# An encoder trunk on one core: four table sums move from GpSimd to VectorE, and the key normalisation moves ahead of two Fourier sums

## The chip, the core and the metric

The kernel runs on one core of one Trainium2 chip. A core has five engines that each work through their own list of instructions and wait for each other by semaphores: TensorE (PE, matrix products into PSUM), VectorE (DVE), ScalarE (ACT), GpSimd (POOL) and SyncE (SP, which here only starts transfers). The metric is the device time of one execution in microseconds; lower is better. Before the change it is 3718.52 us, the median of three runs (3718.04 to 3718.94).

## The reference, cut to what matters

```python
D_MODEL, SEQ, DEPTH = 1024, 512, 2
for l in range(DEPTH):
    h = x @ w_in[l]
    xf, q, k, v, g_f, g_a = jnp.split(h, SPLITS, axis=-1)
    y_f = fourier_mix(xf) @ w_branch_fourier[l]          # real part of a 2-D DFT
    q = apply_axial_rope(rms_norm(q.reshape(b, s, 8, 64), q_norm_g[l]), cos, sin)
    k = apply_axial_rope(rms_norm(k.reshape(b, s, 2, 64), k_norm_g[l]), cos, sin)
    y_a = block_attention(q, k, v) @ w_branch_attn[l]
    mixed = sigmoid(g_f + b_gate[l, 0]) * y_f + sigmoid(g_a + b_gate[l, 1]) * y_a
    x = layer_norm(DEEPNORM_ALPHA * x + mixed @ w_out[l], ln1_g[l], ln1_b[l])
    y_p = peer_ffn(x, ...)     # 128^2 experts, 8 heads, 16 picked per head
    x = layer_norm(DEEPNORM_ALPHA * x + y_p, ln2_g[l], ln2_b[l])

def peer_ffn(...):             # the part that fills most of the time
    # gate: softmax over the 16 best of the product keys; u, v: rows of two tables
    act = gelu(einsum('thkd,td->thk', u_tab[eidx], xc))
    return einsum('thk,thkd->td', gate * act, v_tab[eidx])
```

The kernel doesn't gather rows. It multiplies the whole tables `u_tab` and `v_tab` (16,384 rows each) with all 512 tokens and weighs the result with a dense matrix of gates that is zero where an expert was not picked.

## The kernel before, in words

Weights arrive as pieces of 128x2048 float32. To keep float32 accuracy at a fast matmul type, every operand is split into a high part (rounded) and a low part (what is left), and every product is three matmuls: high by high, high by low, low by high (`product`, L1561 to L1563). The high part of a piece is `part_h`, the low part `part_l`.

Each of the two layers passes through these stages: projections and the Fourier branch, attention (with the gate projections as filler products between its steps), the output projection and a layer norm, the search of the product keys with the first part of the `u` table beside it, then groups of 512 experts (`EG` = 18 of them in a plain form), and then `SG` = 12 groups in which the product with `v_tab` is made with seven half-size products instead of eight (Strassen's scheme), the "seven groups", L1446 on for DVE and L1969 on for PE. The work of one core is written out by hand per engine; the order of the code is the order of the instructions, and each wait names a semaphore and a count.

In a seven group, PE does the following: two chunks of `up` for the next group's activations (24 matmuls each), the products P1, P2, P3, P5 (12 matmuls each), two more chunks of `up`, and the products P4, P7, P6. A product Pi waits for its low part (`v_low`) and, since two pairs of PSUM banks take turns, for the addition of the product two before it (`seven_added`): P3 can't start before P1 has been added up on DVE. ScalarE makes the high parts of the table blocks and the activations (gelu) of each chunk of `up`. GpSimd makes all low parts in the group (4 for `u`, 7 for `v`) and the four sums of table blocks (`table_sum`, L559) from which P5, P7, P6 and P4 are built. VectorE gates the activations (`gate_cross`, `gate_chunk`), forms the sums of the activations (`sums`), their low parts (`raw_lows`, `sum_lows`) and adds the products up (`add_seven`, L1443).

The other place the change touches is the Fourier branch and the norm of the keys. PE makes the position DFT for four groups; for each group ScalarE copies the sine half out of PSUM (`sines`, L653) and DVE combines it with the cosine half into `yf` (L1129 to L1131, then `y_summed`). PE then does ten filler products, and waits for all four `y_summed` and for `q_low` before it turns the query heads (L1741). The keys are normalised (`gained(1)` and `norm_heads`, L1049 to L1064 and L991 to L995), where ScalarE computes the square root (`root`, L607), then rotated (L1076 to L1095), split (L1140) and turned by PE.

Of the kernel before, what the change touches and what calls it, by code (L numbers as in the profile page):

```python
# [118 lines left out]
def build(nc, x, stream, keys, ln0, ln1, ln2, qk_gain, gate_bias, consts, out):  # L119
    ctx = ExitStack()  # L120
    with ctx:
# [376 lines left out]
        def _(pool):  # L498
# [44 lines left out]
            def seven_lows(l, k):  # L543
# [10 lines left out]

                def table_sum(n, lows, out, left, right):
                    pool.wait_ge(v_low.sem, v_low.at(l, 7 * k + lows))
                    if n > 1:
                        pool.wait_ge(t_added.sem, t_added.at(l, 4 * k + n - 1))
                    nc.gpsimd.tensor_tensor(block_of(*out), block_of(*left), block_of(*right),  # L559
                                            ALU.subtract).then_inc(t_added.sem, 1)  # L560

                b11, b12, b21, b22 = (0, 0), (0, 1), (1, 0), (1, 1)
                pool.sem_inc(went_on, 1)
                up_lows(0)
                down_low(P1)
                down_low(P2)
                pool.wait_ge(v_landed[1].sem, v_landed[1].at(l, 16 * k + 16))
                table_sum(1, P1 + 1, b11, b12, b11)
                table_sum(2, P1 + 1, b12, b22, b12)
                down_low(P3)  # L570
                down_low(P5)
                up_lows(1)
                table_sum(3, P3 + 1, b22, b22, b11)
                table_sum(4, P3 + 1, b21, b22, b21)
                for i in (P4, P7, P6):
# [27 lines left out]
        def _(act):  # L603
# [16 lines left out]
            with act.Fori(0, DEPTH) as l:  # L620
# [20 lines left out]
                for g in range(GROUPS):  # L641
                    act.wait_ge(chan_done.sem, chan_done.at(l, g + 2))
                    nc.scalar.copy(Zh[:, g, :, :].rearrange("p a c -> p (a c)"), bank[CHAN_BANK[g + 1]][:]
                                   ).then_inc(chan_high.sem, 1)
                for g in range(GROUPS):
                    if g == GROUPS // 2:
                        act.wait_ge(q_roped.sem, q_roped.at(l, 1))
                        for h in range(2):
                            nc.scalar.copy(q_split[:, 2 * h:2 * h + 2, :, 0, :],
                                           qkv[:, 2 * h:2 * h + 2, 0:S].rearrange("p t (h d) -> p t h d", d=HD)  # L650
                                           ).then_inc(q_high.sem, 1)
                    act.wait_ge(*y_ready(l, g))
                    nc.scalar.copy(sines[:, g, :], bank[SIN_BANK[g]][:, 0:HALF]).then_inc(sines_copied.sem, 1)  # L653
# [18 lines left out]
                for i in range(HEADS):  # L672
                    if i == HEADS // 2:
                        root(root_in.at(l, 2), slice(TB * HEADS, TB * NORMED))
                    stack_copy(i)
# [308 lines left out]
        def _(dve):  # L984
# [54 lines left out]
            with dve.Fori(0, DEPTH) as l:  # L1039
# [78 lines left out]
                for g in range(GROUPS):  # L1118
                    if g == GROUPS // 2:
                        for h in range(2):  # L1120
                            dve.wait_ge(q_high.sem, q_high.at(l, h + 1))
                            nc.vector.tensor_tensor(q_split[:, 2 * h:2 * h + 2, :, 1, :],
                                                    qkv[:, 2 * h:2 * h + 2, 0:S].rearrange("p t (h d) -> p t h d", d=HD),
                                                    q_split[:, 2 * h:2 * h + 2, :, 0, :].bitcast(F32),
                                                    ALU.subtract).then_inc(q_low.sem, 1)
                    dve.wait_ge(*y_ready(l, g))
                    dve.wait_ge(sines_copied.sem, sines_copied.at(l, g + 1))
# [3 lines left out]
                    nc.vector.tensor_copy(yf[:, g, HALF:HALF + 1], yc[:, HALF:HALF + 1]).then_inc(y_summed.sem, 1)  # L1131
                gained(1)
                dve.wait_ge(kv_copied.sem, kv_copied.at(l, 2))
                norm_heads(HEADS, NORMED, TB * HEADS, k_turn, root_out.at(l, 2))
                rope_straight(HEADS, NORMED, TB * HEADS, 1, k_turn)
# [311 lines left out]
                def seven_group(k, par, last):  # L1447

                    next_par = 1 - par
                    sum_lows(k, par, 1)  # L1450
                    if last:
                        gate_chunk(k + 1, 0)
                    else:
                        gate_cross(k + 1, next_par, 0)
                    gate_chunk(k + 1, 1)
                    dve.wait_ge(acc_zero.sem, acc_zero.at(l, 1))
                    add_seven(k, par, P1)
                    if not last:
                        sums(k + 1, next_par, 0)
                    add_seven(k, par, P2)  # L1460
                    if last:
                        end_lows(0, 0)
                    else:
                        raw_lows(k + 1, next_par, 0)
                    add_seven(k, par, P3)
                    add_seven(k, par, P5)
                    if not last:
                        sum_lows(k + 1, next_par, 0)
                    if last:
                        gate_chunk(k + 1, 2)  # L1470
# [636 lines left out]
```

## Time and profile before

| quantity | value |
|---|---|
| median of three runs | 3718.52 us |
| the profiled execution's own time | 3718.94 us |
| its span in the profile | 3716.7 us |
| PE busy | 3671.4 us, 99% |
| DVE busy | 2526.1 us, 68% |
| POOL busy | 2498.0 us, 67% |
| ACT busy | 1150.8 us, 31% |
| mean granted TensorE clock | 0.998 |

The profiled execution took 2.2 us more than its span, for what lies around the first and last instruction. "Busy" of PE overlaps: a matmul of 512 columns is shown with some 0.39 us, but the next begins 0.23 us after it. Where PE stops, this shows in the distance between two starts. In a row of the trace, the arrow at the end names what ended the engine's idle time before it; POOL rows grow longer when POOL has to wait within an instruction, and the same holds for DVE.

### The profile page before, as it was taken

To read this page: it belongs to the slowest core of one execution; us is meant where nothing else is said; L and a number is where in the kernel's file an instruction comes from. 1 tells how busy PE (TensorE), PEld (TensorE's weight loads), DVE (VectorE), ACT (ScalarE), POOL (GpSimd) and SP (SyncE) were. 2 spreads that over 40 slices of the span, in tenths; PEclk is the share of its full clock that TensorE was granted. 3 is DMA by queue.
4 is the path that set the end of the run, shared out by engine and by line. 5 is a ranking of instruction groups with operands and counts; after the bars stand their busy time and mean duration, and the time that the engine had idled before them with its cause. 6 is when DMAs were issued, how large, how long until landed. Compare 5 with 4: busy or idle time off the path is not lost.

```text
span 3716.7 us, 53645 instructions
## 1 busy us (share of the span) xinstructions
PE 3671.4 (99%) x18336; PEld 3032.3 (82%) x18336; DVE 2526.1 (68%) x4281; ACT 1150.8 (31%) x1725; POOL 2498.0 (67%) x1124
## 2 busy tenths in 40 slices
PE   8999999999999999999999999999999999999998
PEld 7778888888888888888887788888888888888886
DVE  7545999994777555555675469999857775555546
ACT  1651134541111134444125412344511111444431
POOL 6445554336777699999764455543377776999995
PEclk9999999999999999999999999999999999999999
DMA  4122245886545433333221223368865553334332
GB/s 154 69 69 103 103 144 176 244 247 247 206 183 192 158 125 113 130 148 117 91 104 69 80 92 113 139 192 243 245 244 191 195 200 136 114 133 148 113 124 79
DMA packets 230084, 555.03 MB, mean 149 GB/s; under 512 B 10048, under 2 KB 141376, under 8 KB 181440
## 3 DMA queue, kind: packets, MB, share of 16 engines
q1 hardware_dynamic: 47968, 337.14, 25.6%
q10 hardware_dynamic: 181984, 216.17, 17.3%
q8 instruction: 78, 1.28, 0.1%
q14 instruction: 54, 0.44, 0.0%
HBM read 446.32 MB, written 106.95 MB: 149 GB/s over the span
## 4 chain that ended last, share of the span: by engine, by line
PE 94%; DVE 3%; POOL 2%; issue 1%; ACT 0%; DMA 0%; POOLq 0%; DVEq 0%; ACTq 0%
PE bank L1561 29%; PE bank L1562 29%; PE bank L1563 29%; PE bank L1890 2%; PE bank L1891 2%; POOL part_l L506 1%; PE bank L1687 1%; PE bank L1850 1%; PE bank L1675 1%; POOL part_h L518 1%; DVE X L1013 1%; DVE X L1015 1%; PE bank L1666 0%; PE bank L1667 0%; DVE stats L999 0%
## 5 line engine op out<-in xcount | busy, mean ns | idle before, releaser
L506 POOL TENSOR_TENSOR part_l<-landing,part_h 128x1024 fp32r<-128x1024 f32 x536 | 1414.6, 2646 | 531.4 <-ACT part_h L766 454.7
L1561 PE MATMUL bank<-XTh,part_h 128*128 128x512 f32 (+1 forms) x2688 | 1047.4, 390 | 5.3 <-ACT Gf L661 2.9
L1563 PE MATMUL bank<-XTh,part_l 128*128 128x512 f32 (+1 forms) x2688 | 1034.1, 385 | 0.0
L1562 PE MATMUL bank<-XTl,part_h 128*128 128x512 f32 (+1 forms) x2688 | 1034.0, 385 | 0.0
L518 POOL TENSOR_SCALAR part_h<-landing 128x1024 fp32r<-128x1024 f32 x316 | 418.1, 1323 | 598.1 <-PE bank L1563 456.5
L1561 PEld LDWEIGHTS bank<-XTh,part_h 128*128 128x128 f32 x2688 | 505.2, 188 | 104.1 <-ACT Gf L661 3.8
L1563 PEld LDWEIGHTS bank<-XTh,part_l 128*128 128x128 f32 x2688 | 505.1, 188 | 101.6
L1562 PEld LDWEIGHTS bank<-XTl,part_h 128*128 128x128 f32 x2688 | 505.6, 188 | 95.5
L552 POOL TENSOR_TENSOR part_l<-vraw,part_h 128x1024 fp32r<-128x1024 f32 x168 | 420.4, 2529 | 42.7 <-ACT part_h L897 42.7
L1561 PE MATMUL bank<-part_h,Wh 128*128 128x512 f32 x1152 | 448.1, 389 | 0.0
L1562 PE MATMUL bank<-part_l,Wh 128*128 128x512 f32 x1152 | 448.1, 389 | 0.0
L1563 PE MATMUL bank<-part_h,Wl 128*128 128x512 f32 x1152 | 448.1, 389 | 0.0
L1337 DVE TENSOR_TENSOR bank<-acts_in,gate 128x512 f32<-128x512 f32 x144 | 302.2, 2144 | 66.0 <-DMA acts_in<-early_acts 58.6
L1358 DVE TENSOR_TENSOR X<-X,bank 128x512 f32<-128x512 f32 x288 | 184.1, 681 | 209.9 <-PE bank L1563 209.9
L846 ACT CAST Wh<-bank 128x512 fp32r<-128x512 f32 x144 | 84.4, 588 | 657.6 <-DVE bank L1337 649.1
L1562 PEld LDWEIGHTS bank<-part_l,Wh 128*128 128x128 f32 x1152 | 216.2, 188 | 45.2
L1563 PEld LDWEIGHTS bank<-part_h,Wl 128*128 128x128 f32 x1152 | 216.2, 188 | 44.8
L1561 PEld LDWEIGHTS bank<-part_h,Wh 128*128 128x128 f32 x1152 | 216.2, 188 | 44.7
L897 ACT CAST part_h<-vraw 128x1024 fp32r<-128x1024 f32 x168 | 170.9, 1044 | 248.4 <-POOL vraw L559 198.5
L755 ACT ACTIVATE early<-bank 128x512 f32<-128x512 f32 x144 | 86.3, 599 | 367.8 <-PE bank L1563 327.1
L1380 DVE TENSOR_TENSOR bank<-bank,gate 128x512 f32<-128x512 f32 x64 | 69.2, 1084 | 188.0 <-ACT bank L870 188.0
L559 POOL TENSOR_TENSOR vraw<-vraw,vraw 128x1024 f32<-128x1024 f32 x72 | 192.0, 2666 | 3.4
(214 smaller groups left out, 5904.0 us busy)
## 6 DMA issues: line engine op xcount, KB each, us to landing
landing<-stream SPq DMA_DIRECT2D x268, 1024.0 KB, 4.8
dense_gates<-spill ACTq DMA_DIRECT2D x32, 2048.0 KB, 9.3
gate<-dense_gates ACTq DMA_DIRECT2D x64, 1024.0 KB, 5.1
vraw<-stream SPq DMA_DIRECT2D x48, 1024.0 KB, 5.1
early_acts<-early ACTq DMA_DIRECT2D x144, 256.0 KB, 2.5
acts_in<-early_acts ACTq DMA_DIRECT2D x36, 1024.0 KB, 7.5
LNP<-ln ACTq DMA_DIRECT2D x4, 1024.0 KB, 5.9
X<-x SPq DMA_DIRECT2D x4, 512.0 KB, 7.3
```

The lines of the kernel that those rows point to most:

```text
L506: nc.gpsimd.tensor_tensor(halves(part_l[s], h), halves(landing[s], h), halves(part_h[s], h).bitcast(F32), ALU.subtract).then_inc(split.sem, 1)
L518: nc.gpsimd.tensor_scalar(halves(part_h[s], h), halves(landing[s], h), 1.0, 0.0, ALU.mult, ALU.add).then_inc(high_part.sem, 1)
L552: nc.gpsimd.tensor_tensor(unit(part_l, i), block_of(*UNIT_BLOCK[i]), unit(part_h, i).bitcast(F32), ALU.subtract).then_inc(v_low.sem, 1)
L559: nc.gpsimd.tensor_tensor(block_of(*out), block_of(*left), block_of(*right), ALU.subtract).then_inc(t_added.sem, 1)
L755: nc.scalar.activation(early[:, slot, :], bank[slot][:], ACT.Gelu).then_inc(early_out.sem, 1)
L846: nc.scalar.copy(Wh[:, par, c, :], bank[first_bank + c][:]).then_inc(w_high.sem, 1)
L897: nc.scalar.copy(unit(part_h, i), block_of(*UNIT_BLOCK[i])).then_inc(v_high.sem, 1)
L1337: nc.vector.tensor_tensor(w, acts_in[par][:, c, :], gate[par][:, :, c], ALU.mult).then_inc(w_full.sem, 1)
L1358: ins = nc.vector.tensor_tensor(xs, xs, new, ALU.add)
L1561: nc.tensor.matmul(dst, sth, mvh, start=first, stop=False)
L1562: nc.tensor.matmul(dst, sth, mvl, start=False, stop=False)
L1563: return nc.tensor.matmul(dst, stl, mvh, start=False, stop=last)
```

## The change

The four table sums of each seven group leave GpSimd and are done by VectorE, in the same form (two inputs in SBUF, 128x1024, result in place). Within a group the order on VectorE also changes: sums 1 and 2 come behind `sum_lows`, sum 3 between `gate_cross` and `gate_chunk` 1, sum 4 behind the addition of P3; `sums` now comes ahead of the addition of P1, `raw_lows` ahead of that of P2, and `sum_lows` ahead of that of P3. In the Fourier branch ScalarE copies the high part of the queries ahead of all four `sines`, the square root for the keys comes between the second and third, and VectorE does `gained(1)` and the norm of the keys between the second and third `yf`.

```diff
@@ GpSimd, seven_lows
-                def table_sum(n, lows, out, left, right):
-                    pool.wait_ge(v_low.sem, v_low.at(l, 7 * k + lows))
-                    if n > 1:
-                        pool.wait_ge(t_added.sem, t_added.at(l, 4 * k + n - 1))
-                    nc.gpsimd.tensor_tensor(block_of(*out), block_of(*left), block_of(*right),
-                                            ALU.subtract).then_inc(t_added.sem, 1)
...
                 up_lows(0)
-                down_low(P1)
-                down_low(P2)
-                pool.wait_ge(v_landed[1].sem, v_landed[1].at(l, 16 * k + 16))
-                table_sum(1, P1 + 1, b11, b12, b11)
-                table_sum(2, P1 + 1, b12, b22, b12)
-                down_low(P3)
-                down_low(P5)
+                for i in (P1, P2, P3, P5):
+                    down_low(i)
                 up_lows(1)
-                table_sum(3, P3 + 1, b22, b22, b11)
-                table_sum(4, P3 + 1, b21, b22, b21)
                 for i in (P4, P7, P6):
                     down_low(i)
@@ ScalarE, the Fourier branch
+                act.wait_ge(q_roped.sem, q_roped.at(l, 1))
+                for h in range(2):
+                    nc.scalar.copy(q_split[:, 2 * h:2 * h + 2, :, 0, :], ...).then_inc(q_high.sem, 1)
                 for g in range(GROUPS):
                     if g == GROUPS // 2:
-                        act.wait_ge(q_roped.sem, q_roped.at(l, 1))
-                        for h in range(2):
-                            nc.scalar.copy(q_split[:, 2 * h:2 * h + 2, :, 0, :], ...).then_inc(q_high.sem, 1)
+                        root(root_in.at(l, 2), slice(TB * HEADS, TB * NORMED))
                     act.wait_ge(*y_ready(l, g))
                     nc.scalar.copy(sines[:, g, :], bank[SIN_BANK[g]][:, 0:HALF]).then_inc(sines_copied.sem, 1)
...
                 for i in range(HEADS):
-                    if i == HEADS // 2:
-                        root(root_in.at(l, 2), slice(TB * HEADS, TB * NORMED))
                     stack_copy(i)
@@ VectorE, the Fourier branch (inside "if g == GROUPS // 2", behind the low part of the queries)
+                        gained(1)
+                        dve.wait_ge(kv_copied.sem, kv_copied.at(l, 2))
+                        norm_heads(HEADS, NORMED, TB * HEADS, k_turn, root_out.at(l, 2))
...
-                gained(1)
-                dve.wait_ge(kv_copied.sem, kv_copied.at(l, 2))
-                norm_heads(HEADS, NORMED, TB * HEADS, k_turn, root_out.at(l, 2))
@@ VectorE, seven_group
+                    def table_sum(n, out, left, right):
+                        nc.vector.tensor_tensor(block_of(*out), block_of(*left), block_of(*right),
+                                                ALU.subtract).then_inc(t_added.sem, 1)
...
                     sum_lows(k, par, 1)
+                    dve.wait_ge(v_landed[1].sem, v_landed[1].at(l, 16 * k + 16))
+                    dve.wait_ge(v_low.sem, v_low.at(l, 7 * k + (P1 + 1)))
+                    table_sum(1, b11, b12, b11)
+                    dve.wait_ge(t_added.sem, t_added.at(l, 4 * k + 1))
+                    table_sum(2, b12, b22, b12)
                     if last:
                         gate_chunk(k + 1, 0)
                     else:
                         gate_cross(k + 1, next_par, 0)
+                    dve.wait_ge(v_low.sem, v_low.at(l, 7 * k + (P3 + 1)))
+                    dve.wait_ge(t_added.sem, t_added.at(l, 4 * k + 2))
+                    table_sum(3, b22, b22, b11)
                     gate_chunk(k + 1, 1)
+                    if not last:
+                        sums(k + 1, next_par, 0)
                     dve.wait_ge(acc_zero.sem, acc_zero.at(l, 1))
                     add_seven(k, par, P1)
-                    if not last:
-                        sums(k + 1, next_par, 0)
-                    add_seven(k, par, P2)
                     if last:
                         end_lows(0, 0)
                     else:
                         raw_lows(k + 1, next_par, 0)
-                    add_seven(k, par, P3)
-                    add_seven(k, par, P5)
+                    add_seven(k, par, P2)
                     if not last:
                         sum_lows(k + 1, next_par, 0)
+                    add_seven(k, par, P3)
+                    dve.wait_ge(t_added.sem, t_added.at(l, 4 * k + 3))
+                    table_sum(4, b21, b22, b21)
+                    add_seven(k, par, P5)
```

On VectorE, in a seven group of the kernel before, from the low part of the activation sums (L1420) to the addition of P1 (L1443, into `acc_100`):

```order
L1420 TENSOR_TENSOR sum_l_108<-sum_of_110,sum_h_106 128x4x256
L1386 REGISTER_ALU
L1387 REGISTER_ALU
L1389 TENSOR_TENSOR sum_of_111<-bank,gate_123 128x256
L1390 TENSOR_TENSOR bank<-bank,gate_123 128x256
L1391 REGISTER_ALU
L1392 TENSOR_TENSOR sum_of_111<-bank,sum_of_111 128x256
L1379 REGISTER_ALU
L1380 TENSOR_TENSOR bank<-bank,gate_123 128x512
L1435 ISA
L1436 REGISTER_ALU
L1443 TENSOR_TENSOR acc_100<-acc_100,bank 128x512 x2
```

The same stretch on VectorE now; `vraw_98` and `vraw_99` are the two table pieces, and the lines are those of the changed kernel (1404 for 1420, 1373 to 1376 for 1389 to 1392, 1364 for 1380, 1427 for 1443; rows of register work left out):

```order
L1404 TENSOR_TENSOR sum_l_108<-sum_of_110,sum_h_106 128x4x256
...
L1434 TENSOR_TENSOR vraw_98<-vraw_99,vraw_98 128x2x512
...
L1434 TENSOR_TENSOR vraw_99<-vraw_99 128x2x512
...
L1373 TENSOR_TENSOR sum_of_111<-bank,gate_123 128x256
L1374 TENSOR_TENSOR bank<-bank,gate_123 128x256
...
L1376 TENSOR_TENSOR sum_of_111<-bank,sum_of_111 128x256
...
L1434 TENSOR_TENSOR vraw_99<-vraw_99,vraw_98 128x2x512
...
L1364 TENSOR_TENSOR bank<-bank,gate_123 128x512
...
L1385 TENSOR_TENSOR sum_of_111<-sum_of_111,bank 128x256
...
L1387 TENSOR_TENSOR sum_of_111<-sum_of_111,bank 128x256
...
L1389 TENSOR_TENSOR sum_of_111<-bank,sum_of_111 128x256
...
L1427 TENSOR_TENSOR acc_100<-acc_100,bank 128x512 x2
```

Three table sums (L1434) and the three activation sums (L1385 to L1389) now stand ahead of the addition of P1.

On ScalarE, in the Fourier branch of the kernel before, from the first `sines` to the first stacked query head (L649 is the high part of the queries, L661 the first gate, L667 the copy of a stacked head; the square root of the keys, L607, comes behind four of these with a table load of its own):

```order
L653 COPY sines<-bank 128x256
L652 REGISTER_ALU
L653 COPY sines<-bank 128x256
L647 REGISTER_ALU
L649 CAST q_split<-qkv 128x16x64 x2
L652 REGISTER_ALU
L653 COPY sines<-bank 128x256
...
L661 ACT_TABLE_LOAD
L661 ACTIVATE Gf<-bank,GB 128x512
...
L607 ACT_TABLE_LOAD
L607 ACTIVATE rs<-rs 128x8
```

The same on ScalarE now (L632 for L649, L639 for L653, L592 for L607, L647 for L661):

```order
L632 CAST q_split<-qkv 128x16x64 x2
L638 ISA
L639 COPY sines<-bank 128x256
L638 REGISTER_ALU
L639 COPY sines<-bank 128x256
L591 REGISTER_ALU
L592 ACTIVATE rs<-rs 128x8
L638 REGISTER_ALU
L639 COPY sines<-bank 128x256
...
L647 ACT_TABLE_LOAD
L647 ACTIVATE Gf<-bank,GB 128x512
```

The square root of the keys now stands ahead of the third `sines`, without a table load of its own.

## Rows read from the trace of the kernel before

**Rows 1.** The page, part 1: busy time and share of the span.

```profile
PE 3671.4 (99%) x18336; PEld 3032.3 (82%) x18336; DVE 2526.1 (68%) x4281; ACT 1150.8 (31%) x1725; POOL 2498.0 (67%) x1124
```

**Rows 2.** Waits of PE: us in total, times, longest.

```profile
PE bank L1561 <- ACT Gf L661: 2.9, 2, 1.4
PE bank L1741 <- DVE k_split L1140: 1.3, 2, 0.7
```

**Rows 3.** Timeline (start, length, engine), PE, a seven group: P3's first matmul.

```profile
1480.42 0.39 PE L1561 MATMUL bank<-part_h,sum_h 128*128 128x512 f32 x1
```

**Rows 4.** Timeline, DVE, the same seven group.

```profile
1465.50 1.22 DVE L1420 TENSOR_TENSOR sum_l<-sum_of,sum_h 128x1024 fp32r<-128x1024 f32 x1
1470.35 0.62 DVE L1389 TENSOR_TENSOR sum_of<-bank,gate 128x256 f32<-128x256 f32 x1 [3.63 <-ACT bank L870]
...
1475.79 1.10 DVE L1380 TENSOR_TENSOR bank<-bank,gate 128x512 f32<-128x512 f32 x1 [3.83 <-ACT bank L870]
1477.90 1.28 DVE L1443 TENSOR_TENSOR acc<-acc,bank 128x512 f32<-128x512 f32 x2 [1.00 <-PE bank L1563]
...
1480.00 0.42 DVE L1405 TENSOR_TENSOR sum_of<-bank,sum_of 128x256 f32<-128x256 f32 x1
```

**Rows 5.** Timeline, POOL, the same seven group.

```profile
1465.70 5.63 POOL L552 TENSOR_TENSOR part_l<-vraw,part_h 128x1024 fp32r<-128x1024 f32 x2 [0.59 <-ACT part_h L897]
1471.29 2.39 POOL L559 TENSOR_TENSOR vraw<-vraw,vraw 128x1024 f32<-128x1024 f32 x1
...
1476.17 4.77 POOL L552 TENSOR_TENSOR part_l<-vraw,part_h 128x1024 fp32r<-128x1024 f32 x2
```

**Rows 6.** Timeline, ACT, the same seven group.

```profile
1470.23 1.04 ACT L897 CAST part_h<-vraw 128x1024 fp32r<-128x1024 f32 x1
...
1475.67 1.04 ACT L897 CAST part_h<-vraw 128x1024 fp32r<-128x1024 f32 x1
```

**Rows 7.** Timeline, DVE and POOL, behind the last seven group.

```profile
1794.44 3.24 POOL L506 TENSOR_TENSOR part_l<-landing,part_h 128x1024 fp32r<-128x1024 f32 x1
1795.35 3.41 DVE L1491 TENSOR_TENSOR acc<-acc,acc 128x1024 f32<-128x1024 f32 x1
1797.64 2.03 POOL L518 TENSOR_SCALAR part_h<-landing 128x1024 fp32r<-128x1024 f32 x1
```

**Rows 8.** Timeline, DVE, Fourier branch of layer 0.

```profile
87.06 0.41 DVE L1129 TENSOR_TENSOR yf<-bank,sines 128x256 f32<-128x256 f32 x1
...
87.79 0.41 DVE L1129 TENSOR_TENSOR yf<-bank,sines 128x256 f32<-128x256 f32 x1
...
88.51 2.34 DVE L1122 TENSOR_TENSOR q_split<-qkv,q_split 128x1024 fp32r<-128x1024 f32 x2
...
92.57 0.41 DVE L1049 TENSOR_TENSOR tables<-C,QKG 128x256 f32<-128x256 f32 x1
...
99.34 0.20 DVE L991 RECIPROCAL rs<-rs 128x8 f32<-128x8 f32 x1
```

**Rows 9.** Timeline, POOL, the same stretch.

```profile
91.51 1.06 POOL L518 TENSOR_SCALAR part_h<-landing 128x1024 fp32r<-128x1024 f32 x1 [6.52 <-issue]
```

**Rows 10.** Timeline, ACT, the same stretch.

```profile
87.25 2.00 ACT L649 CAST q_split<-qkv 128x1024 fp32r<-128x1024 f32 x2
...
101.99 0.21 ACT L607 ACTIVATE rs<-rs 128x8 f32<-128x8 f32 x1
...
113.26 1.28 ACT L661 ACT_TABLE_LOAD   x1
```

**Rows 11.** Timeline, PE: the turning of the queries begins; the layer boundary.

```profile
97.99 0.38 PE L1741 MATMUL bank<-C,q_split 128*128 128x128 f32 x2
...
1863.63 0.79 PE L1561 MATMUL bank<-part_h,XTh 128*128 128x512 f32 x1 [3.15 <-issue]
```

**Rows 12.** Windows: busy (instructions) of PE, PEld, DVE, ACT, POOL; PEclk; DMA, GB/s.

```profile
1863.00:1869.90 6.90, 6.26 (x15) 4.92 (x16) 6.35 (x15) 0.20 (x1) 5.43 (x3) 0.51 0.40 154
1869.90:1876.80 6.90, 6.90 (x32) 5.70 (x31) 4.74 (x4) 0.00 (x0) 0.00 (x0) 1.00 0.38 146
```

More of the change, by code:

```diff
@@ L553, in down_low @@
                                             ALU.subtract).then_inc(v_low.sem, 1)
-                def table_sum(n, lows, out, left, right):
-                    pool.wait_ge(v_low.sem, v_low.at(l, 7 * k + lows))
-                    if n > 1:
-                        pool.wait_ge(t_added.sem, t_added.at(l, 4 * k + n - 1))
-                    nc.gpsimd.tensor_tensor(block_of(*out), block_of(*left), block_of(*right),
-                                            ALU.subtract).then_inc(t_added.sem, 1)
-                b11, b12, b21, b22 = (0, 0), (0, 1), (1, 0), (1, 1)
                 pool.sem_inc(went_on, 1)
                 up_lows(0)
-                down_low(P1)
-                down_low(P2)
-                pool.wait_ge(v_landed[1].sem, v_landed[1].at(l, 16 * k + 16))
-                table_sum(1, P1 + 1, b11, b12, b11)
-                table_sum(2, P1 + 1, b12, b22, b12)
-                down_low(P3)
-                down_low(P5)
+                for i in (P1, P2, P3, P5):
+                    down_low(i)
                 up_lows(1)
-                table_sum(3, P3 + 1, b22, b22, b11)
-                table_sum(4, P3 + 1, b21, b22, b21)
                 for i in (P4, P7, P6):
@@ L644, in _ @@
                                    ).then_inc(chan_high.sem, 1)
+                act.wait_ge(q_roped.sem, q_roped.at(l, 1))
+                for h in range(2):
+                    nc.scalar.copy(q_split[:, 2 * h:2 * h + 2, :, 0, :],
+                                   qkv[:, 2 * h:2 * h + 2, 0:S].rearrange("p t (h d) -> p t h d", d=HD)
+                                   ).then_inc(q_high.sem, 1)
                 for g in range(GROUPS):
                     if g == GROUPS // 2:
-                        act.wait_ge(q_roped.sem, q_roped.at(l, 1))
-                        for h in range(2):
-                            nc.scalar.copy(q_split[:, 2 * h:2 * h + 2, :, 0, :],
-                                           qkv[:, 2 * h:2 * h + 2, 0:S].rearrange("p t (h d) -> p t h d", d=HD)
-                                           ).then_inc(q_high.sem, 1)
+                        root(root_in.at(l, 2), slice(TB * HEADS, TB * NORMED))
                     act.wait_ge(*y_ready(l, g))
@@ L1447, in seven_group @@
                 def seven_group(k, par, last):
+                    def table_sum(n, out, left, right):
+                        nc.vector.tensor_tensor(block_of(*out), block_of(*left), block_of(*right),
+                                                ALU.subtract).then_inc(t_added.sem, 1)
                     next_par = 1 - par
+                    b11, b12, b21, b22 = (0, 0), (0, 1), (1, 0), (1, 1)
                     sum_lows(k, par, 1)
+                    dve.wait_ge(v_landed[1].sem, v_landed[1].at(l, 16 * k + 16))
[3 more added lines that the diff above has]
+                    table_sum(2, b12, b22, b12)
                     if last:
```

## The prediction

> **What bounds the kernel now.** I read four views. First the page's busy times: PE is busy for 99% of the span [rows 1], so only time in which PE stands still or works more slowly can move the end. Second the waits of PE: the longest of those inside the program are small, 2.9 us in two waits for a gate and 1.3 us in two for the low part of the keys [rows 2]. Hence little can be won: whatever the change does for POOL (67% busy) or DVE, it can give back only those few microseconds, and everything else it does is cost. Third the timeline of one seven group, for PE, DVE, POOL and ACT [rows 3 to 6]; there are 12 such groups in each of the 2 layers, 24 in all. In it the reader is to see that PE starts P3 at 1480.42 [rows 3] straight behind P2, and that DVE had P1 added up by 1477.90 + 1.28 = 1479.18 [rows 4]. So DVE is early by 1480.42 - 1479.18 = 1.24 us there; that is the whole cover of what is put ahead of this addition. Fourth the timeline of the Fourier branch [rows 8 to 11], where PE begins to turn the queries at 97.99 [rows 11], right behind its fillers.
>
> **What a table sum costs on DVE.** The trace has none, but its nearest row is L1420: two inputs in SBUF, the same 1024 elements, 1.22 us [rows 4]. That is its length alone. The same view shows a second thing: POOL's two low parts that began at 1465.70, 0.2 us behind it, took 5.63 us [rows 5], where the two at 1476.17 took 4.77. POOL was held up while DVE worked. Behind the last group both engines are in this state without a pause [rows 7]: POOL's L506 takes 3.24 instead of 2.39 (half of 4.77), DVE's L1491 takes 3.41 instead of 1.22, and POOL's next, L518, 2.03 instead of the 1.06 of rows 9. The lengths fit only if each waits for the whole instruction of the other, in turn: DVE's L1491, issued right behind another one, let POOL's waiting L506 go first and lost 3.41 - 1.22 = 2.2 us. So I price a table sum at 1.22 us, plus what is left of POOL's instruction when it is issued, up to 2.2 us more. Bounds for one: 1.22 and 3.4 us.
>
> The Trainium skill, "Advanced Engine Details and Errata", section VectorE Performance Modes, says that GpSimd and VectorE instructions that use both SBUF ports for one tensor block each other, and "VectorE: DVE Perf Modes" ("Why `tensor_tensor` can't do 2×_2P or 4×") that a tensor_tensor never works in such a mode; by these two alone the table sums would pass POOL freely. "SBUF — State Buffer" (SBUF: two separate sides) adds that two SBUF inputs are enough for the lock. The trace decides for the second: L1420 and L1491 are tensor_tensor, and were held and did hold.
>
> **The seven groups, step by step** (times of the group in rows 3 to 6). POOL's low part of P1 ends at about 1468.95 (the first of the two in 5.63 us, the second taking 2.39), and P2's starts at once. Table sum 1 waits for P1's low part, so it finds POOL in P2's, until about 1471.2, and runs to 1472.4. P3's high part is ready at 1470.23 + 1.04 = 1471.27 [rows 6], so POOL has issued P3's low part meanwhile (no table sums stand ahead of it any more) and gets in next, until 1474.65. Table sum 2 waits for sum 1's signal, loses that turn, and ends at 1475.9. `gate_cross`, which ran at 1470.35 [rows 4], begins only now; its first instruction takes 0.62 and the two others as much or little less, so it ends at 1477.5. Sum 3 would be next; but ACT made P5's high part at 1475.67 to 1476.71 [rows 6], and POOL went into its low part at once, until 1479.0. Sum 3: 1479.0 to 1480.2. `gate_chunk` 1.10 [rows 4]: 1481.3. The three activation sums, 0.42 each with 0.03 between [rows 4]: 1482.7. The addition of P1, 1.28: 1484.0. PE wanted it at 1480.42, so it stops for 3.6 us.
>
> What is queued behind is late too, but covered: the addition of P2 is needed 12 matmuls (2.6 us at the 6.9 / 32 of rows 12) after P3 starts, and comes some 2.3 us after that of P1; sum 4 and P4's high part then have the 10.9 us of two chunks of `up`. Each next group starts from PE's own P6, so the stop repeats and doesn't grow. The last group of a layer has a plain gate of 1.1 us in place of `gate_cross` (1.6) and no activation sums (1.3) in this place: some 3.6 - 1.3 = 2.3 us. Sum: 22 x 3.6 + 2 x 2.3 = 83.8 us. Bounds for a regular group: nothing, if DVE's 3 x 1.22 us slip in while it would idle (the idle of 3.63 and 3.83 us in rows 4 would hold them); and 3.6 + 2.2 = 5.8 us if one more turn is lost.
>
> POOL gets 4 x 2.39 = 9.6 us of free time per group; nothing on PE waits for it there, so this gives nothing.
>
> **The Fourier branch.** ACT's `q_split` copies, 2.00 us from 87.25 [rows 10], now come ahead of `sines`: the first `sines` ends at 89.6 instead of 85.1, and DVE's first two `yf` (0.73 us apart [rows 8]) end at 91.05, just when PE's fillers want them: no loss. DVE's two low parts of the queries (2.34 us alone) follow; POOL's L518 of 91.51 [rows 9] gets between them, 1.0 us more: 94.4. Then the norm of the keys. Before, from L1049 at 92.57 to the end of L991 at 99.54 it took 6.97 us [rows 8], beside the same POOL instructions: 101.3. The square root 0.21 and two hand-overs, three small instructions of 0.17: 102.2. Two `yf`: 103.7. PE wanted to turn the queries at 97.99, and waits for all four `yf`: a stop of 5.8 us with the hand-over. Bounds: 1.7 us if POOL's work never meets DVE's (some 2.6 us for the norm in place of 6.97), 8.5 us if each of its short instructions loses a turn.
>
> Gains against it: the keys' norm is done early, so the wait for their low part goes (0.65 us per layer, half of 1.3), and so does most of that for the gate (2.9 / 2 = 1.45), since its table load of 1.28 us at 113.26 [rows 10] was needed only because the keys' square root had loaded another table in between; counted with the pipeline's refill, 2.1 us. Net 3.7 us per layer, 7.4 us in all. If this cover were gone (the gates late for another reason), 11.6 us.
>
> **The clock.** After PE stood still for 3.15 us at the layer boundary [rows 11], the granted clock read 0.51 for 6.9 us, its 1.2 GHz level, and PE made 15 matmuls there against 32 in the 6.9 us after it at 1.00, 2.4 GHz [rows 12]; the row behind begins with PE running, so I count 15 matmuls lost less the 0.6 us of the stop: 3.2 us. The two stops in the Fourier branch are longer (5.8 us): I take the fall in both, 6.4 us. The 24 stops of 3.6 us are barely longer than the one that cost the clock. One case is thin evidence; I take 2 in 3, so 16 x 3.2 = 51 us, with 0 and 24 x 3.2 = 77 us as bounds.
>
> **Sum**, against the profiled execution's own 3718.9 us (0.4 over the median of the three runs): 3718.9 + 83.8 + 7.4 + 6.4 + 51 = 3867.5; less the 0.4, about 3867 us, 4.0% slower.
>
> **Rivals.**
> 1. The stops come, but the clock holds in the groups: 3718.5 + 83.8 + 7.4 + 6.4 = 3816 us. For it: one fall behind one stop is all there is to go by, and here PE works at full speed between the stops. Against it: these stops are longer than that one.
> 2. DVE keeps its turn: sum 2 goes right behind sum 1 (1473.7), `gate_cross` ends at 1475.3, sum 3 waits for P3's low part (1476.1), ends at 1477.3, and P1 is added up by 1481.1: 0.65 us per group, 16 us in all, too short for the clock: 3718.5 + 16 + 7.4 + 6.4 = 3748 us. Rows 7 speak against it.
> 3. Not slower: POOL doesn't hold DVE on these sums. Sum 1 would end at 1470.3, sum 2 at 1471.5, sum 3, waiting for P3's low part (1473.7), at 1475.0, P1's addition at 1479.6, 0.8 us before PE wants it. It decides whether this addition ends before 1480.4. Then the groups cost nothing, the Fourier branch 1.7 - 2.1 = -0.4 us a layer: 3718 us, at best 3714 with both waits of PE gone. By the first two pages above this would be the outcome; rows 4, 5 and 7 show the hold.
> 4. The clock falls in every group: 3867 + 26 = 3893 us.
>
> **How the numbers follow.** The forecast (3.6 us a group, clock falling in a good part of them, 3835 to 3880) 45%; rival 4 and up to 3905, 15%; rival 1 and few falls, 3795 to 3835, 21%; rival 2, 11%; rival 3, 5%; over 3905, 3%. The range 3795 to 3905 holds 81%. A change under 0.2% (7.4 us) can't be told from none here. Of rival 3 I give 1 in 100 to faster by more than that (rows 2 leave it nearly no room) and 4 to the same; with 2 more for short stops and a mild Fourier branch: faster 0.01, same 0.06, slower 0.93.
>
> **What would show each step.** In the profile after: PE idle before P3's first matmul, 3.6 us in each group, put down to DVE's addition (L1427); each group 3.6 us longer; L1434 on DVE at 3.4 us in its longest rows and never overlapping a low part of POOL; P5's low part ahead of sum 3. PE idle 5.8 us before the queries are turned, and no idle before the keys. PEclk near 0.5 for some 7 us behind each stop. I am wrong if P1 is added up before PE wants it, if L1434 stays at 1.22 us beside a busy POOL, or if the clock never falls.

## The result, and the profile after

The changed kernel takes 3816.86 us (median of 4 runs, 3814.53 to 3822.85) against 3718.28 us before (3717.81 to 3718.94): 2.7% slower, ratio 1.0267, 95% interval 1.025 to 1.0285. The range of 3795 to 3905 us holds it; the forecast of 3867 us does not meet it. It fell into the band of rival 1, whose sum was 3816 us. The profiled execution took 3824.81 us with a span of 3823.0 us.

The page of the kernel after, busy times (to set beside [rows 1]) and two of its costliest groups (line, engine, operation, tiles, shapes, count; then busy us and mean ns, and the idle time before them):

```profile
PE 3697.9 (97%) x18336; PEld 3045.7 (80%) x18336; DVE 2794.2 (73%) x4377; ACT 1146.7 (30%) x1721; POOL 2297.4 (60%) x1028
...
L1560 PE MATMUL bank<-part_h,sum_h 128*128 128x512 f32 x384 | 159.0, 414 | 72.4 <-DVE acc L1427 72.4
...
L1434 DVE TENSOR_TENSOR vraw<-vraw,vraw 128x1024 f32<-128x1024 f32 x72 | 177.9, 2471 | 50.3 <-POOL part_l L552 50.3
```

PE is no longer busy without a break (97% for 99%), and 96 instructions have gone from POOL to DVE. The new group L1434 holds 72 of the 96 table sums: they average 2.47 us where L1420, an instruction of the same size, took 1.22 [rows 4]. Sum 2 of each group has another form (`vraw<-vraw`) and stands in a group of its own; it takes 3.30 us in all 24, so the 96 average 2.68 us.

Waits of PE after (total us, times, longest), to set beside [rows 2]; both waits shown there are gone, and two new ones head the list:

```profile
PE bank L1560 <- DVE acc L1427: 72.4, 22, 3.3
PE bank L1740 <- DVE yf L1118: 12.5, 2, 6.2
```

A regular group, which answers to [rows 3 to 6], 1452 to 1467 us: DVE, from the first table sum to the addition of P1.

```profile
1452.41 3.40 DVE L1434 TENSOR_TENSOR vraw<-vraw,vraw 128x1024 f32<-128x1024 f32 x1 [2.28 <-POOL part_l L552]
1455.86 3.30 DVE L1434 TENSOR_TENSOR vraw<-vraw 128x1024 f32<-128x1024 f32 x1
1459.08 0.60 DVE L1373 TENSOR_TENSOR sum_of<-bank,gate 128x256 f32<-128x256 f32 x1
...
1460.59 3.10 DVE L1434 TENSOR_TENSOR vraw<-vraw,vraw 128x1024 f32<-128x1024 f32 x1
1463.62 1.06 DVE L1364 TENSOR_TENSOR bank<-bank,gate 128x512 f32<-128x512 f32 x1
...
1465.96 1.27 DVE L1427 TENSOR_TENSOR acc<-acc,bank 128x512 f32<-128x512 f32 x2
```

POOL in the same stretch:

```profile
1449.06 9.01 POOL L552 TENSOR_TENSOR part_l<-vraw,part_h 128x1024 fp32r<-128x1024 f32 x3 [0.53 <-ACT part_h L881]
1460.20 2.40 POOL L552 TENSOR_TENSOR part_l<-vraw,part_h 128x1024 fp32r<-128x1024 f32 x1 [2.13 <-ACT part_h L881]
```

PE, the last matmul of P2 and the first of P3:

```profile
1463.61 0.39 PE L1562 MATMUL bank<-part_h,raw_l 128*128 128x512 f32 x1
1467.29 0.50 PE L1560 MATMUL bank<-part_h,sum_h 128*128 128x512 f32 x1 [3.29 <-DVE acc L1427]
```

The reader is to see three sums of 3.40, 3.30 and 3.10 us where 1.22 us is the length of one alone: 2.2, 2.1 and 1.9 us of them are lost turns. POOL's low parts fit between them: P5's began at 1460.20, as DVE went into the last piece of `gate_cross`, and sum 3 of 1460.59 ended only behind it. P1 is added up at 1465.96 + 1.27 = 1467.23. PE starts 1467.29 - 1463.61 = 3.68 us after its last matmul, where 0.23 us is the pace, so the stop is 3.45 us.

The Fourier branch of layer 0, which answers to [rows 8]: DVE, the norm of the keys between the two pairs of `yf`.

```profile
91.21 3.20 DVE L1106 TENSOR_TENSOR q_split<-qkv,q_split 128x1024 fp32r<-128x1024 f32 x2
94.33 2.61 DVE L1033 TENSOR_TENSOR tables<-C,QKG 128x256 f32<-128x256 f32 x1
...
98.11 2.83 DVE L1044 TENSOR_TENSOR k_turn<-qkv 128x512 f32<-128x512 f32 x1
...
101.91 0.20 DVE L975 RECIPROCAL rs<-rs 128x8 f32<-128x8 f32 x1
...
103.16 0.42 DVE L1116 TENSOR_TENSOR yf<-bank,sines 128x256 f32<-128x256 f32 x1 [0.21 <-DVE rs L979]
```

PE there, to set beside [rows 11]:

```profile
98.14 0.39 PE L1562 MATMUL bank<-XTh,part_l 128*128 128x512 f32 x1
...
104.77 3.67 PE L1740 MATMUL bank<-C,q_split 128*128 128x128 f32 x16 [6.23 <-DVE yf L1118]
```

From start to start that is 6.63 us, a stop of 6.4 us. The last `yf` ended at 104.70.

Because both kernels issue the same 18336 matmuls in the same order, the distance from each start to the next can be compared one by one. That gives a full account of the 106.1 us from first to last matmul between the two profiled executions:

| where | us |
|---|---|
| 22 stops before P3, 3.45 each | 76.0 |
| slower first matmuls behind these stops, 0.14 each | 3.1 |
| clock falls in the groups | 15.7 |
| Fourier branch, layer 0 and layer 1 | 7.2 + 5.8 |
| layer boundary (clock low for 3.4 us, not 6.9) | -1.8 |

(The 0.14 us, and with it the split of the second and third line, is from two experiments below in which the clock never fell: 3.0 and 3.1 us beside their 22 stops.) In runs near the median 8 us of this are missing, and they are runs with a mean granted clock of 0.994 or 0.995 where the profiled one has 0.992: the falls are what varies.

Windows of the kernel after (length; busy and count of PE, PEld, DVE, ACT, POOL; PEclk; DMA, GB/s), behind two of the stops, to set beside [rows 12]:

```profile
1329.00:1332.50 3.50, 3.50 (x11) 2.71 (x10) 3.50 (x3) 0.58 (x1) 2.38 (x1) 0.51 0.02 5
1332.50:1340.00 7.50, 7.50 (x34) 6.19 (x33) 4.23 (x6) 2.00 (x2) 3.39 (x2) 1.00 0.40 141
...
1373.50:1380.30 6.80, 6.23 (x15) 4.94 (x16) 6.34 (x8) 2.10 (x3) 2.37 (x1) 0.50 0.14 28
```

The first fall is over after 3.4 us, with 11 matmuls made, and so costs half as much as that of [rows 12]; the second is of its kind. Of the 22 stops 13 cost no clock at all, 8 cost it for 3.4 us and one for 6.8 us.

### The profile page after: what moved, and what is told of

It is laid out like the page before. It is cut to its first block, busy times and chain, and to the rows that moved or that the text cites. A ratio compares the mean times of both kernels' runs of the same rounds, so it can differ in the third digit from the quotient of the medians.

```text
span 3823.0 us, 53665 instructions
## 1 busy us (share of the span) xinstructions
PE 3697.9 (97%) x18336; PEld 3045.7 (80%) x18336; DVE 2794.2 (73%) x4377; ACT 1146.7 (30%) x1721; POOL 2297.4 (60%) x1028
## 4 chain that ended last, share of the span: by engine, by line
PE 68%; POOL 15%; issue 13%; DVE 4%; ACT 0%; POOLq 0%; DMA 0%; DVEq 0%; ACTq 0%
PE bank L1560 20%; PE bank L1561 20%; PE bank L1562 20%; POOL part_l L552 7%; POOL part_l L506 7%; PE bank L1889 2%; PE bank L1890 2%; PE bank L1686 1%; PE bank L1849 1%; PE bank L1674 1%; POOL part_h L518 1%; DVE X L997 1%; DVE X L999 1%; PE bank L1665 0%; PE bank L1666 0%
## 5 line engine op out<-in xcount | busy, mean ns | idle before, releaser
L506 POOL TENSOR_TENSOR part_l<-landing,part_h 128x1024 fp32r<-128x1024 f32 x536 | 1435.9, 2684 | 683.5 <-ACT part_h L750 454.1
L552 POOL TENSOR_TENSOR part_l<-vraw,part_h 128x1024 fp32r<-128x1024 f32 x168 | 444.8, 2662 | 186.3 <-ACT part_h L881 185.7
L1560 PE MATMUL bank<-part_h,sum_h 128*128 128x512 f32 x384 | 159.0, 414 | 72.4 <-DVE acc L1427 72.4
L1434 DVE TENSOR_TENSOR vraw<-vraw,vraw 128x1024 f32<-128x1024 f32 x72 | 177.9, 2471 | 50.3 <-POOL part_l L552 50.3
L854 ACT ACTIVATE bank<-bank 128x512 f32<-128x512 f32 x112 | 65.2, 582 | 438.6 <-PE bank L1562 438.6
```

The lines of the kernel that those rows point to most:

```text
L506: nc.gpsimd.tensor_tensor(halves(part_l[s], h), halves(landing[s], h), halves(part_h[s], h).bitcast(F32), ALU.subtract).then_inc(split.sem, 1)
L552: nc.gpsimd.tensor_tensor(unit(part_l, i), block_of(*UNIT_BLOCK[i]), unit(part_h, i).bitcast(F32), ALU.subtract).then_inc(v_low.sem, 1)
L1434: nc.vector.tensor_tensor(block_of(*out), block_of(*left), block_of(*right), ALU.subtract).then_inc(t_added.sem, 1)
L1560: nc.tensor.matmul(dst, sth, mvh, start=first, stop=False)
```

## The experiments

Kernels of one part each come first, then those that test the mechanism. The times of the kernel before beside them were 3718.18, 3717.89 and 3717.51 us.

**1. The groups alone, the keys alone.** `sevens_only` is the changed kernel with the Fourier branch of before; `keys_only` is the kernel before with only the Fourier branch changed.

> Only the seven groups are changed; the Fourier branch and the keys stay as before. If the two parts add up, PE stops 3.45 us before P3 in 22 groups, 76 us, and the clock falls behind some of them, 10 to 16 us: 3804 us (3798 to 3812). If the parts need each other (the late Fourier branch shifts the later stages), it comes out elsewhere by more than 5 us.

> Only the Fourier branch and the keys are changed; the seven groups stay as before. By the reading of the changed kernel's profile PE stops 6.4 us before the queries are turned in each layer, wins back about 2.2 us of the two waits behind, and pays 1.5 to 3 us for the clock: 3718 + 13 = 3731 us (3728 to 3734). Rival: the stop only takes the place of waits that came later anyway, and the part costs nothing or gains up to 4 us: 3714 to 3718 us.

Measured: `sevens_only` 3804.04 us (3796.51 to 3810.24), ratio 1.0226 (1.021 to 1.0241); `keys_only` 3730.42 us (3728.88 to 3731.26), ratio 1.0032 (1.002 to 1.0044). Waits of PE in `sevens_only`:

```profile
PE bank L1561 <- DVE acc L1428: 72.4, 22, 3.3
```

and in `keys_only`:

```profile
PE bank L1740 <- DVE yf L1133: 12.5, 2, 6.3
```

Each part brings its own stop, unchanged, and the two add up: 85.9 + 12.2 = 98.1 us against 98.6 us for both. In `sevens_only` the clock fell behind 7 of the 22 stops.

**2. The same sums, later.** `sums_spread` is `sevens_only` with one sum instead of three ahead of P1's addition. DVE and POOL do the same work as in `sevens_only`, and only the places on DVE differ:

```diff
                     table_sum(1, b11, b12, b11)
-                    dve.wait_ge(t_added.sem, t_added.at(l, 4 * k + 1))
-                    table_sum(2, b12, b22, b12)
...
-                    table_sum(3, b22, b22, b11)
                     gate_chunk(k + 1, 1)
-                    if not last:
-                        sums(k + 1, next_par, 0)
...
                     add_seven(k, par, P1)
+                    if not last:
+                        sums(k + 1, next_par, 0)
+                    add_seven(k, par, P2)
...
+                    table_sum(2, b12, b22, b12)
...
+                    table_sum(3, b22, b22, b11)
                     add_seven(k, par, P3)
...
                     table_sum(4, b21, b22, b21)
```

> Seven groups only, table sums still on VectorE, but only sum 1 ahead of P1's addition; the activation sums behind it again, sums 2 and 3 behind the addition of P2, sum 4 behind that of P3. If the cost is the place (work and lost turns ahead of P1's addition), no stop is left and the time is that of the kernel before: 3718 us (3717 to 3722). Rival: VectorE loses turns wherever the sums stand, and other additions or the low parts of P4, P7, P6 are late: stops of 1 us or more per group, 3740 us or more.

Measured: 3718.0 us (3716.92 to 3718.95), ratio 1.0 (0.999 to 1.0009), and no stop before P3. The group of the sums, by line, in `sums_spread`:

```profile
L1435 DVE TENSOR_TENSOR vraw<-vraw,vraw 128x1024 f32<-128x1024 f32 x72 | 181.4, 2519 | 51.1 <-POOL part_l L552 50.3
```

and sums 1 to 3 in one of its groups, sum 1 ahead of the addition that PE waits for (L1428) and two behind it:

```profile
1428.15 3.41 DVE L1435 TENSOR_TENSOR vraw<-vraw,vraw 128x1024 f32<-128x1024 f32 x1 [2.28 <-POOL part_l L552]
...
1437.05 1.29 DVE L1428 TENSOR_TENSOR acc<-acc,bank 128x512 f32<-128x512 f32 x2 [1.02 <-PE bank L1563]
...
1441.91 1.21 DVE L1435 TENSOR_TENSOR vraw<-vraw 128x1024 f32<-128x1024 f32 x1
1443.15 3.30 DVE L1435 TENSOR_TENSOR vraw<-vraw,vraw 128x1024 f32<-128x1024 f32 x1
```

In a regular group the sums lose two turns here, sum 1 (3.41 us) and sum 3 (3.30), where the changed kernel loses three: sum 2 takes 1.21 us. The averages of the two groups, 2.52 and 2.47 us, hide this, since both leave sum 2 out; over all 96 sums it is 2.21 for 2.68 us. The two turns and all four sums cost nothing. So neither the sums nor lost turns as such are the price; the price is what stands ahead of the addition of P1, whose cover is 1.24 us. The run moves the three activation sums back as well. They are 1.3 us of what stood there by their rows; no run moves them alone, so how the 3.45 us divide between them and the table sums is read from the rows and not shown by a run.

**3. POOL out of the way.** Here DVE's order stays that of `sevens_only`, and one or two low parts of POOL are held back, so that a sum finds it idle. `p5_low_later`:

```diff
-                for i in (P1, P2, P3, P5):
+                for i in (P1, P2, P3):
                     down_low(i)
+                pool.wait_ge(t_added.sem, t_added.at(l, 4 * k + 3))
+                down_low(P5)
```

`both_lows_later` adds the same for P3, with `t_added.at(l, 4 * k + 2)`.

> The kernel with only the seven groups changed, and GpSimd's low part of P5 waits for table sum 3. VectorE's order and its own work stay the same. By the theory of turns sum 3 no longer stands behind that low part: 1.22 us instead of 3.10, the stop falls from 3.45 to about 1.6 us in 22 groups and the clock holds: 3718 + 35 = 3753 us (3748 to 3760). Rival: the stop is VectorE's own added work (three sums of 1.22 us and the activation sums), GpSimd has no part in it: unchanged, about 3804 us.

> As the one before, and GpSimd's low part of P3 also waits for table sum 2. By the theory of turns sum 2 takes 1.22 us instead of 3.30, sum 3 then waits for P3's low part; the stop falls to about 0.6 us in 22 groups: 3730 us (3724 to 3738). Rival (VectorE's own work): about 3804 us.

Measured: 3756.03 us (3755.52 to 3757.1), ratio 1.0103 (1.0086 to 1.012), and 3739.38 us (3739.01 to 3739.82), ratio 1.0058 (1.0041 to 1.0075). The sums in a group of `p5_low_later`, DVE:

```profile
1433.70 3.40 DVE L1437 TENSOR_TENSOR vraw<-vraw,vraw 128x1024 f32<-128x1024 f32 x1 [2.28 <-POOL part_l L552]
1437.13 3.30 DVE L1437 TENSOR_TENSOR vraw<-vraw 128x1024 f32<-128x1024 f32 x1
...
1441.87 1.22 DVE L1437 TENSOR_TENSOR vraw<-vraw,vraw 128x1024 f32<-128x1024 f32 x1
```

and in `both_lows_later`:

```profile
1431.33 3.41 DVE L1439 TENSOR_TENSOR vraw<-vraw,vraw 128x1024 f32<-128x1024 f32 x1 [2.28 <-POOL part_l L552]
1434.77 1.23 DVE L1439 TENSOR_TENSOR vraw<-vraw 128x1024 f32<-128x1024 f32 x1
...
1438.69 1.23 DVE L1439 TENSOR_TENSOR vraw<-vraw,vraw 128x1024 f32<-128x1024 f32 x1 [1.19 <-POOL part_l L552]
```

Waits of PE in `p5_low_later`:

```profile
PE bank L1563 <- DVE acc L1430: 31.8, 22, 1.6
```

and in `both_lows_later`:

```profile
PE bank L1565 <- DVE acc L1432: 14.3, 22, 0.8
```

Each low part that is held back turns one sum of 3.3 or 3.1 us into one of 1.22, and the stop shrinks with it, from 3.45 to 1.6 and to 0.8 us. The second step is 0.8 us and not 2.1, since sum 3 now waits for P3's low part, which starts later: the idle 1.19 us in the last row. This was 0.2 us a group more than expected, and the slower first matmuls of the table above add 0.14, which no expectation had; together they put `both_lows_later` 1.4 us above its range of 3724 to 3738 us, so that expectation missed by a little, with the mechanism as expected. With stops of 1.6 and 0.8 us the clock fell behind none of the 44.

**4. A longer stop.** `longer_stop` is `sevens_only` with two reductions (1.29 us together) into a scratch tile ahead of the last activation sum, to see the clock behind a stop that is otherwise the same:

```diff
+                    if p == 0:
+                        for n in range(2):
+                            nc.vector.tensor_reduce(attr[:, n:n + 1], w1[:], AX_X, ALU.max)
                     nc.vector.tensor_tensor(s_of(S4), w1[:, 0:HALF], s_of(S2), ALU.subtract).then_inc(s_added.sem, 1)
```

> The kernel with only the seven groups changed, and VectorE does two reductions of a bank more (0.69 us each, results unused) among the activation sums ahead of P1's addition, which lengthens the stop from 3.45 to about 4.8 us: 22 x 4.8 = 105 us. If the share of stops that cost the clock grows steeply with their length, the clock falls behind nearly all: 35 to 70 us more, 3858 to 3893 us. Rival: the share stays near 9 of 22, as in the changed kernel: about 3837 us.

Measured: 3871.11 us (3870.11 to 3871.88), ratio 1.0412 (1.0395 to 1.043). Waits of PE, and the window of one low stretch with the one behind it:

```profile
PE bank L1564 <- DVE acc L1431: 98.6, 22, 4.5
```

```profile
1367.10:1373.90 6.80, 4.50 (x11) 3.53 (x12) 6.80 (x10) 2.75 (x4) 2.38 (x1) 0.50 0.00 0
1373.90:1380.80 6.90, 6.90 (x32) 5.70 (x31) 4.28 (x6) 2.00 (x2) 2.70 (x2) 1.00 0.42 152
```

The stops are 4.64 us, and the clock fell behind all 22, for 6.8 us behind 21 of them. By the account of all starts the stops make 102.1 us, the slower first matmuls 3.1 and the falls 47.7: 2.2 us each and not the 3.2 I had used. The row shows why: the low stretch begins at 1367.1, while PE still stands (it started P3 at 1369.40), so PE works only 4.5 of the 6.8 us at the low level and loses half of these.

**5. The gain of the keys' part without its stop.** `root_first` is the kernel before with the keys' square root moved ahead of the gates, and nothing else:

```diff
                 act.wait_ge(y_summed.sem, y_summed.at(l, GROUPS))
+                root(root_in.at(l, 2), slice(TB * HEADS, TB * NORMED))
                 fill_gates(-2)
                 for i in range(HEADS):
-                    if i == HEADS // 2:
-                        root(root_in.at(l, 2), slice(TB * HEADS, TB * NORMED))
                     stack_copy(i)
```

`root_spread` is that with the groups of `sums_spread`; it asks whether POOL's freed 9.6 us per group are worth anything once nothing is paid for them.

> The kernel before with one line moved: ScalarE takes the square root for the keys ahead of the first gate of the fillers, where the table of the square root is still loaded. Two table loads per layer go. If the wait for the gate behind the keys was that table load, and the late key norm was the root behind four copies, both waits of PE go: 1.3 + 0.7 = 2.0 us per layer, 3714.3 us (3713.5 to 3715.5). Rival: ScalarE now stands waiting for VectorE's norm, the first gate and the stacked heads come late, and PE stops there instead: 3718 us or more.

> The square root ahead of the first gate (as in root_first) together with the table sums on VectorE behind P1's and P2's additions (as in sums_spread). If PE alone sets the time and GpSimd's 9.6 free microseconds per group are worth nothing, it is the time of root_first: 3714.5 us. Rival: a less loaded GpSimd shortens its chain behind the last seven group, on which PE waits a little: up to 1 us less, 3713.5 us.

Measured: `root_first` 3714.57 us (3714.15 to 3715.56), ratio 0.9991 (0.9982 to 1.0); `root_spread` 3714.22 us (3713.61 to 3715.25), ratio 0.9991 (0.9982 to 1.0). ACT in `root_first`:

```profile
99.70 0.21 ACT L607 ACTIVATE rs<-rs 128x8 f32<-128x8 f32 x1 [7.86 <-DVE rs L990]
99.92 1.28 ACT L661 ACT_TABLE_LOAD   x1
...
113.20 1.48 ACT L661 ACTIVATE Gf<-bank,GB 128x512 f32<-128x512 f32 x2
```

The gates behind the keys start at 113.20 without the table load that stood at 113.26 in [rows 10], and PE's wait for the gate is gone in both layers. In the account of all starts PE gains 1.42 us at that place in each layer, 2.8 us in all. The ratio alone can't tell the 3.6 us between the medians from no change, but all 22 runs of the two kernels were faster than the fastest of the kernel before (3716.76 us). Between the two there is 0.35 us: POOL's freed time is worth nothing.

The time of `root_first` met its expectation partly by luck. The second wait, for the low part of the keys, was to go too and didn't; it stands in the waits of PE in `root_first` as before:

```profile
PE bank L1740 <- DVE k_split L1139: 1.3, 2, 0.7
```

DVE in front of it:

```profile
106.35 4.12 DVE L1139 TENSOR_TENSOR k_split<-qkv,k_split 128x512 fp32r<-128x512 f32 x2 [2.85 <-ACT k_split L676]
```

The norm is done earlier, but DVE then waits 2.85 us for ACT's copy of the keys, which still stands behind the eight stacked heads. The other 1.3 us that the profiled execution gained are at the layer boundary, where the clock was low for 3.4 us only, with 9 matmuls made, and not for the 6.9 us of [rows 12]:

```profile
1862.50:1865.90 3.40, 3.40 (x9) 2.65 (x9) 3.33 (x7) 0.00 (x0) 3.32 (x3) 0.50 0.61 255
```

**6. The rest of the keys' part.** `norm_behind` has the change's early `q_split` copies on ACT, but DVE's norm back behind all four `yf`, and the square root ahead of the gates as in `root_first`. So it differs from `root_first` only by the copies standing ahead of the first `sines`.

> Keys part only, with ScalarE's copies of the queries ahead of the first sines as in the change, but the norm of the keys back behind the four yf on VectorE, and its square root ahead of the first gate on ScalarE. If the stop of 6.4 us came from the norm standing ahead of the last two yf, it goes, and the time is that of root_first, 3714.6 us (3714 to 3716). Rival: part of the stop came from the copies standing ahead of the first sines (the yf start 2.7 us later), and some remains: 3717 us or more.

Measured: 3720.02 us (3719.18 to 3720.95), ratio 1.0006 (0.9997 to 1.0015), 5.5 us over `root_first`: my expectation missed and its rival held. DVE in `norm_behind`:

```profile
89.48 0.42 DVE L1127 TENSOR_TENSOR yf<-bank,sines 128x256 f32<-128x256 f32 x1 [2.33 <-ACT sines L652]
...
90.94 3.19 DVE L1120 TENSOR_TENSOR q_split<-qkv,q_split 128x1024 fp32r<-128x1024 f32 x2
...
101.66 0.20 DVE L989 RECIPROCAL rs<-rs 128x8 f32<-128x8 f32 x1
```

and in `root_first`:

```profile
87.15 0.41 DVE L1128 TENSOR_TENSOR yf<-bank,sines 128x256 f32<-128x256 f32 x1
...
88.61 2.34 DVE L1121 TENSOR_TENSOR q_split<-qkv,q_split 128x1024 fp32r<-128x1024 f32 x2
...
99.46 0.20 DVE L990 RECIPROCAL rs<-rs 128x8 f32<-128x8 f32 x1
```

The first `yf` is 2.3 us late, the low parts of the queries then meet POOL (3.19 for 2.34 us), and the norm ends 2.2 us later. In the account of all starts PE pays 1.2 us in front of the second half of the queries and 1.1 us in front of the keys, with a little behind them 2.4 us in each layer. The other 0.9 us of the profiled difference are at the layer boundary, where the clock was low for 6.8 us here and for 3.4 us in `root_first`.

## Why the prediction was right and wrong, step by step

**The stop in the groups: right, to 4%.** Set against the moment at which PE wants P3 (1480.42 in the prediction, 1463.84 here), each station came where it was put:

| station | predicted | measured |
|---|---|---|
| sum 1 ends | -8.0 | -8.0 |
| sum 2 ends | -4.5 | -4.7 |
| sum 3 ends | -0.2 | -0.15 |
| `gate_chunk` ends | +0.9 | +0.8 |
| activation sums end | +2.3 | +2.2 |
| P1 added up | +3.6 | +3.4 |

The pricing from [rows 7], that each engine waits out the whole instruction of the other and that they take turns, carried this. Rival 2 (DVE keeps its turn, 0.65 us per group) and rival 3 (no hold, none) are out by the three rows of L1434, and experiments 2 and 3 show that the cause is where the sums stand (those of the table and of the activations together) and what POOL does meanwhile. The sections of the Trainium skill that the prediction weighed first, "Advanced Engine Details and Errata" (VectorE Performance Modes) with "VectorE: DVE Perf Modes" (Why `tensor_tensor` can't do 2×_2P or 4×) would have let these sums pass; the trace, with 3.40 us beside a busy POOL and 1.22 us beside an idle one, agrees with "SBUF — State Buffer" (SBUF: two separate sides) that two inputs in SBUF are enough.

**The last group of a layer: wrong, 4.6 us.** The term "2 x 2.3 us" measured nothing. I took the regular stop and subtracted the shorter DVE work, but kept the third lost turn. DVE in the last group of layer 0, after:

```profile
1814.29 3.30 DVE L1434 TENSOR_TENSOR vraw<-vraw 128x1024 f32<-128x1024 f32 x1
1817.51 1.08 DVE L1364 TENSOR_TENSOR bank<-bank,gate 128x512 f32<-128x512 f32 x1
1818.50 1.22 DVE L1434 TENSOR_TENSOR vraw<-vraw,vraw 128x1024 f32<-128x1024 f32 x1
```

POOL's next low part there:

```profile
1818.64 3.36 POOL L552 TENSOR_TENSOR part_l<-vraw,part_h 128x1024 fp32r<-128x1024 f32 x1 [2.13 <-ACT part_h L881]
```

The gate of 1.08 us instead of `gate_cross` let sum 3 in at 1818.50, 0.14 us ahead of POOL. Where two engines take turns, a shorter instruction ahead can be worth a whole turn (1.9 us), not its own length.

**The Fourier branch: right in its place and sum, and in both halves a little short.** The stop was 6.4 us for 5.8 predicted: the low parts of the queries ended at 94.41 as predicted (94.4), but the norm to the end of L975 took 7.8 us (94.33 to 102.11) where I had carried over 6.97 from before. The gains were 0.8 and 1.4 us at the two waits, 2.2 for 2.1. With its clock the branch costs 7.2 and 5.8 us, 13.0 in all, where the sum had 7.4 + 6.4 = 13.8. One phrase of it says too little: "no loss" for the copies ahead of the first `sines`. It holds for the fillers, where PE lost under 0.1 us, but not for the branch: experiment 6 shows that with the norm behind the four `yf` the copies alone cost 2.4 us a layer, since they push DVE's whole chain later and onto POOL's instructions. The prediction had this delay in its stop, whose chain it starts from the late 91.05, without saying so; no run takes the copies alone out of the changed kernel.

**The clock in the groups: wrong, and it is the error of the forecast.** The step that failed is the term for the clock: 16 falls by 3.2 us, 51 us; measured were 15.7 us in the profiled execution, and some 8 us less at the median. Both factors were too large: 9 falls in place of 16, and 8 of the 9 lasted 3.4 us and cost about 1.6 us each. I had one fall to go by, behind a stop of 3.15 us, and took its price for the price of all. (That price was loosely counted too: 15 matmuls at 0.23 us less 0.6 us are 2.8 us, and only the 17 between 32 and 15 give 3.2.) Experiments 3 and 4 put other stops at the same place: those of 1.6 us never cost the clock, those of 3.45 us now and then, those of 4.64 us always. Stops that are alike to 0.01 us went either way, so their length does not decide for one of 3.45 us; what does, no run here tests, and it stays open.

Summed up, the forecast was 50 us too high: 43 for the clock in the groups (51 less the 8 of a median run), 5 for the last groups, 2 for the layer boundary, where the clock was low for half as long as before, and 1 for the Fourier branch. Two more misses cancel: the 22 stops were 3.2 us less in all than predicted, and their slower first matmuls, a term the sum didn't have, added 3.1. Rival 1's 3816 us came so close partly by luck: its 4.6 us for the last groups stand for falls of the clock that it had excluded.

## What to carry to other kernels

Before work is moved from POOL to DVE, look at what stands behind it in DVE's queue and how early that is now: here it decided between 0 and 86 us for the same instructions, with a cover of 1.24 us for what stood ahead of the addition. Price a DVE instruction with two SBUF inputs beside a busy POOL at its own length plus the rest of POOL's instruction, and go through the turns one by one. Relieving an engine for which nobody waits gave nothing here, even where it cost nothing. And where a time comes out as expected, look whether the waits that were to go have gone: in `root_first` one of two had.

## What the hardware showed beyond that

The clock's price isn't fixed. Low stretches were 3.4 or 6.8 us long; PE loses about half of what it works in them: some 1.6 us in a short one, 2.2 us where a long one began 2.3 us before PE restarted, and 2.9 us where it began 0.6 us before. A stop costs 0.14 us more than its length through its slower first matmuls (0.50 for 0.39 us at 1467.29), with the clock full. And the stops before P3 came out at 3.45 to 3.46 us in all 22 groups, so the hand-over by turns was as regular here as a fixed delay.
